# Weight chunks of a decoder layer loaded two at a time: 1 MiB transfers into a ring of pairs

## The chip, the cores and the metric

The kernel runs on the 8 cores of one Trainium2 chip, all with the same program. Its time is that of the slowest core, in microseconds (us). Each core has five engines (PE for matmuls, DVE, ACT and POOL for element-wise work, SP for issuing transfers) and 16 DMA engines that move data between its part of the HBM and its SBUF. Cores 0 to 3 are on one die, 4 to 7 on the other.

## What is computed

One decoder layer for a prompt of 256 tokens and 8 decoding sequences of 8 tokens, all in fp32. Cut to its matrix products:

```
mod = silu(c) @ w_ada + b_ada            # 2048 x 12288
u   = x * (1 + scale1) + shift1
q, k, v, f, q', k', v', g, gA, gB = split(u @ w_in)
oA  = forgetting_attention(q, k, v, f);  oB = retention(q', k', v', g)
merged = sigmoid(gA) * (oA @ w_pa) + sigmoid(gB) * (oB @ w_pb)
x   = LN(ALPHA * x + gate1 * (merged @ w_o))
a, b = split(u2 @ w_up);  h = gelu(conv3(a)) * b
x   = LN(ALPHA * x + gate2 * (h @ w_down))
```

The prompt's tokens are divided over the cores (32 each, and one decoding sequence each), and every core needs all weights, some 365 MB. The weights are what the time is about.

## The kernel before

**The stream of chunks.** All weights lie in HBM as one array `w` of 696 chunks, in the order in which they are used. A chunk is 128 partitions by `CW = 1024` fp32 columns, 512 KiB, so 4 KiB for each partition. The function `weave` sets the order: first `ada` groups and the first head's tiles, then, up to chunk 359, the tiles of the other heads (`ka`, `va`, `kr`, `vr`) with `ada`, `qr`, `qa`, `gr`, `ga` and `gb` groups between them, and from the merge on (`MERGE0`, chunk 360) `pa`, `pb`, `o`, and then `a`, `b` and `down` in turn. A tile's chunk takes 24 matmuls of 266 columns, every other chunk 4 of 512 columns.

**The way of one chunk.** SP loads it into a slot of a ring (`load`, line 477; the transfer is line 483). ACT rounds it to fp32r into one of `HI = 6` buffers `w_hi` (`split`, lines 706 to 713). DVE writes the rest, raw minus `w_hi`, as `w_lo` over the raw slot itself (line 899, through the helper of line 894). PE multiplies with both (line 1149) and counts the semaphore `used` up by one. So a slot stays taken from the issue of its load until PE is through with its chunk.

**The rings.** `RAW = 11` slots hold the chunks up to the merge; `MORE = 4` further slots lie where `x` and the paged keys lay, and join once the last head's attention is done. Each slot has its own semaphore `landed`. `LEAVES[n]` is the chunk that leaves the slot of chunk n: n - 11, from chunk 375 on n - 15. SP waits for `used` of that chunk, and its queue is strictly in order. `x` (2128 KB) is loaded behind chunk 13, `consts` (1170 KB) behind chunk 31, `few` (427 KB) behind chunk 1.

**ACT's place.** ACT and DVE work through a list (`SCHEDULE`) in which the conversion of chunk n + 4 (n + 3 from the merge on) stands ahead of the other work of chunk n: copies of results out of PSUM (`row_buf`), `u_hi`, the heads' work. ACT converts chunk n only when chunk n - 6 is used. What stands behind a conversion in ACT's queue waits when the chunk has not landed.

```
def load(n):
    if GROWN <= n < GROWN + MORE:
        is_b_taken(sp, "attend", H - 1)
    elif n >= RAW:
        chunk_used(sp, LEAVES[n])
    sp.dma_start(raw[SLOT[n]][:], a["w"][n, :, :]).then_inc(landed[SLOT[n]], 16)
```

Of the kernel before, what the change touches and what calls it, by code (L numbers as in the profile page):

```python
# [18 lines left out]
ALU = mybir.AluOpType  # L19
ACT = mybir.ActivationFunctionType  # L20
AX = mybir.AxisListType
F32 = mybir.dt.float32
# [4 lines left out]
P = 128  # L27
# [27 lines left out]


CW = 1024
RAW = 11
MORE = 4
HI = 6  # L60
LEAD = 4
# [131 lines left out]
CHUNKS = sum(u[3] for u in UNITS)  # L193
MERGE0 = next(e[1] for e in SCHEDULE if e[0] == "chunk" and e[2] == "pa")

GROWN = MERGE0 + RAW
SLOT = [n % RAW if n < GROWN else (RAW + n - GROWN if n < GROWN + MORE else None) for n in range(CHUNKS)]
for _n in range(GROWN + MORE, CHUNKS):
    SLOT[_n] = SLOT[_n - RAW - MORE]
FILLS = [SLOT[:n].count(SLOT[n]) for n in range(CHUNKS)]  # L200
LEAVES = [n - RAW if n < GROWN else n - RAW - MORE for n in range(CHUNKS)]

# [36 lines left out]
def build(nc, a):  # L239
# [3 lines left out]
    def place(name, shape, dt=F32, offset=None):  # L243
        size = -(-int(np.prod(shape[1:])) * 4 // 32) * 32
        if offset is None:
            offset = top[0]
            top[0] += size
        assert offset + size <= limit, (name, offset, size, limit)
        return nc.alloc_sbuf_tensor_at(name, shape, dt, offset=offset)
# [9 lines left out]


    raw_at = top[0]
    raw = [place(f"raw{s}", [P, CW]) for s in range(RAW)]
    w_lo = [place(f"w_lo{s}", [P, CW], F32R, offset=raw_at + s * CW * 4) for s in range(RAW)]
    w_hi = [place(f"w_hi{s}", [P, CW], F32R) for s in range(HI)]
    consts = place("consts", [P, N_CONST])
# [4 lines left out]
    x_at = top[0]  # L270
    x = place("x", [P, KD, T])
    k_past = place("k_past", [P, NPG, H * PAGE], offset=x_at)
    v_past = place("v_past", [P, NPG, H * DH], offset=x_at + NPG * H * PAGE * 4)
    for s in range(MORE):
        raw.append(place(f"raw{RAW + s}", [P, CW], offset=x_at + s * CW * 4))
        w_lo.append(place(f"w_lo{RAW + s}", [P, CW], F32R, offset=x_at + s * CW * 4))
    u_hi_at = top[0]
    u_hi = place("u_hi", [P, KD, T], F32R)
# [96 lines left out]
    with ctx:  # L375
# [6 lines left out]
        def sem(name):  # L382
            return ctx.enter_context(nc.semaphore(name))

        landed = [sem(f"landed{s}") for s in range(RAW + MORE)]
        hi_made, lo_made, used = sem("hi_made"), sem("lo_made"), sem("used")
        c_in, x_in, consts_in, few_in, small_in, idx_in = (
            sem(n) for n in ("c_in", "x_in", "consts_in", "few_in", "small_in", "idx_in"))
# [59 lines left out]
        def is_b_taken(eng, job, h):  # L448
            eng.wait_ge(b_taken, B_NO[job, h] + 1)
# [11 lines left out]
        def chunk_used(eng, n):  # L461
            eng.wait_ge(used, n + 1)
# [12 lines left out]
        @block.sync  # L475
        def _(sp):
            def load(n):

                if GROWN <= n < GROWN + MORE:
                    is_b_taken(sp, "attend", H - 1)  # L480
                elif n >= RAW:
                    chunk_used(sp, LEAVES[n])
                sp.dma_start(raw[SLOT[n]][:], a["w"][n, :, :]).then_inc(landed[SLOT[n]], 16)

            sp.dma_start(c_raw[:], a["c"]).then_inc(c_in, 16)
            for n in range(RAW):
                load(n)
                if n == 1:
                    sp.dma_start(few[:], a["few"]).then_inc(few_in, 16)
            for n in range(RAW, CHUNKS):  # L490
                load(n)
                if n == RAW + 2:
                    sp.dma_start(x[:], a["x"]).then_inc(x_in, 16)
                if n == RAW + 20:
                    sp.dma_start(consts[:], a["consts"]).then_inc(consts_in, 16)

            sp.wait_ge(conv_kept, 2 * NFF)
            sp.dma_start(a["conv"], conv_out[:]).then_inc(out_done, 16)
            for s, made in ((Y_DVE, y_made), (Y_POOL, y_made_2)):
                sp.wait_ge(made, 1)  # L500
                sp.dma_start(a["y"][:, s, :], r[:, s, :]).then_inc(out_done, 16)
            for q in range(2):
                sp.wait_ge(state_out[q], 16 * (H // 2))
            sp.wait_ge(kept_out, 3 * 16)
            sp.wait_ge(out_done, 3 * 16)
# [198 lines left out]
        def _(act):  # L704
            def copy(out, in_, scale=1.0):
                return nc.scalar.activation(out, in_, ACT.Copy, scale=scale)  # L706

            def split(n):

                if n >= HI:  # L710
                    chunk_used(act, n - HI)
                act.wait_ge(landed[SLOT[n]], 16 * (FILLS[n] + 1))
                copy(w_hi[n % HI][:], raw[SLOT[n]][:]).then_inc(hi_made, 1)

            act.wait_ge(c_in, 16)
            nc.scalar.activation(c_exp[:], c_raw[:], ACT.Exp, scale=-1.0).then_inc(c_exp_made, 1)
            split(0)
            act.wait_ge(c_silu, 3)
            act.wait_ge(cleared, 1)
            c_parts = c_hl[:, 0:KD * 4].rearrange("p (k c) -> p k c", c=4)  # L720
            copy(c_parts[:, :, 0:2], c_raw[:]).then_inc(c_hi_made, 1)
            for n in range(1, LEAD):
                split(n)

            for e in SCHEDULE:
                what = e[0]
                if what == "chunk":
                    for n in SPLITS[e[1]]:
                        split(n)
                elif what == "rows_of":  # L730

                    unit, n = e[1:], ROWS_NO[e[1:]]
# [15 lines left out]
                elif what == "tile":  # L748
                    name, h = e[1:]
                    n, t = TILE_NO[name, h], tile[name][h % 2]  # L750
# [128 lines left out]
                elif what == "norm_part":  # L879
                    norm, g = e[1:]  # L880
                    s = slice(GB * g, GB * g + GB)
# [10 lines left out]
        def _(dve):  # L892
            def tt(out, in0, in1, op):
                return nc.vector.tensor_tensor(out, in0, in1, op)  # L894

            def split(n):

                dve.wait_ge(hi_made, n + 1)
                tt(w_lo[SLOT[n]][:], raw[SLOT[n]][:], w_hi[n % HI][:].bitcast(F32), ALU.subtract).then_inc(lo_made, 1)

            def sum_of(bank):
                return bank[:, 0:GB * R].rearrange("p (k t) -> p k t", k=GB)
# [9 lines left out]
            dve.wait_ge(c_silu, 2)  # L912
            tt(c_raw[:], c_raw[:], c_exp[:], ALU.mult).then_inc(c_silu, 1)
            split(0)
            dve.wait_ge(c_hi_made, 1)
            c_parts = c_hl[:, 0:KD * 4].rearrange("p (k c) -> p k c", c=4)
# [5 lines left out]
            for n in range(1, LEAD):  # L922
                split(n)
# [6 lines left out]
            for e in SCHEDULE:  # L930
                what = e[0]
                if what == "chunk":
                    for n in SPLITS[e[1]]:
                        split(n)
                elif what == "use":
                    kind, g, unit = e[1], e[2], e[1:]
                    s = slice(4 * g, 4 * g + 4)
# [27 lines left out]
                    elif kind in ("o_out", "down_out"):  # L965
                        n = g + 4 * (kind == "down_out")
# [16 lines left out]
                elif what == "u_parts":  # L983
                    g = e[1]
                    s = slice(4 * g, 4 * g + 4)
                    dve.wait_ge(u_hi_made, g + 1)
                    tt(u_lo[:, s, :], x[:, s, :], u_hi[:, s, :].bitcast(F32), ALU.subtract).then_inc(u_lo_made, 1)
                elif what == "use3" and e[1] == "qr":
                    g = e[2]
                    s = slice(4 * g, 4 * g + 4)  # L990
# [10 lines left out]
                elif what == "use2" and e[1] in ("ga", "gb"):  # L1001
                    n = SIG_NO[e[1:]] + 1
# [39 lines left out]
                elif what == "rows":  # L1042
# [3 lines left out]
                    for c in range(3):  # L1046
                        n = P if c < 2 else NEW
# [55 lines left out]
                elif what == "norm_part":  # L1103
                    norm, g = e[1:]
                    s = slice(GB * g, GB * g + GB)
# [3 lines left out]
                elif what == "norm_mean":  # L1109
# [9 lines left out]
                    s = Y_DVE if norm else slice(0, KD)  # L1119
# [436 lines left out]
```

## Time and profile before

| | before |
|---|---|
| three runs | 1190.69, 1195.94, 1196.36 us, median 1195.94 |
| the profiled execution | 1190.69 us, span of its slowest core 1188.7 us |
| spans of the 8 cores | 1178.8 to 1188.7 us |
| granted TensorE clock, mean of each core | 0.920 to 0.953 |
| PE, DVE, ACT, POOL busy | 87%, 77%, 68%, 20% |
| moved by DMA | 374.47 MB, mean 315 GB/s |
| the weights' transfers | 696, 512.0 KB each, median 11.7 us from issue to landing |

Times in the trace are counted from the first instruction of core 2, the slowest. No engine is busy throughout, so the bound changes with the stage: it has to be read by stretches, from the share of time in which the DMA engines are busy beside that of PE.

### The profile page before, as it was taken

The page shows a single profiled execution, that of the slowest core. Times are in us where ns is not written, and L with a number is a line of the kernel's source. Part 1 is how long each engine was busy: PE and PEld are TensorE (multiplying, and loading weights), DVE is VectorE, ACT ScalarE, POOL GpSimd, SP SyncE. Part 2 cuts the span into 40 slices and gives each one's busy share as a digit, 9 for nine tenths or more (in the row PEclk, how much of TensorE's full clock was granted, in tenths as well). Part 3 has the DMA queues.
Part 4 walks back from the last instruction along what each step waited for, and adds up shares of the span by engine and source line. Part 5 has one row for each costly group of instructions (what it writes and reads, how often), then busy time and mean ns, then how long its engine had stood idle before and what let it go on. Part 6 is the DMA issues. An engine that isn't in the chain of part 4 may idle for free.

```text
span 1188.7 us, 14464 instructions; the slowest of 8 cores (1178.8 to 1188.7 us)
## 1 busy us (share of the span) xinstructions
PE 1032.2 (87%) x5098; PEld 805.7 (68%) x5098; DVE 917.3 (77%) x984; ACT 803.4 (68%) x1007; POOL 231.8 (20%) x289
## 2 busy tenths in 40 slices
PE   5578889999999999999998887699888877788877
PEld 3457578888888898989886654577665655455555
DVE  4576867787877777777789987788877877787777
ACT  4566757777766667666667777577766766676765
POOL 3032352120312020202032300221122022201210
PEclk8878989999999999999999999777778899999988
DMA  9997999999999989899999999999999999999994
GB/s 267 330 328 266 336 327 331 316 320 316 320 336 311 291 287 313 293 310 300 309 313 315 337 325 329 338 318 327 340 327 331 340 325 328 344 324 329 339 322 141
DMA packets 102827, 374.47 MB, mean 315 GB/s; under 512 B 11870, under 2 KB 12286, under 8 KB 102498
## 3 DMA queue, kind: packets, MB, share of 16 engines
q1 hardware_dynamic: 101186, 369.22, 94.4%
q0 software_dynamic: 1568, 4.32, 1.3%
q8 instruction: 41, 0.67, 0.2%
q14 instruction: 32, 0.26, 0.1%
HBM read 371.65 MB, written 1.84 MB: 314 GB/s over the span
## 4 chain that ended last, share of the span: by engine, by line
PE 54%; DMA 24%; DVE 7%; POOL 7%; ACT 4%; issue 3%; SPq 0%; ACTq 0%; POOLq 0%; DVEq 0%
PE bank L1149 52%; DMA raw<-in_w 24%; DVE w_lo L894 6%; ACT w_hi L706 3%; POOL conv_t L539 3%; POOL x L554 2%; POOL conv L539 2%; POOL a_ext L686 1%; PE bank L1155 1%; PE bank L1248 0%; DVE u_lo L894 0%; ACT u_hi L706 0%; ACT a_ext L706 0%; DVE r L894 0%; ACT row_buf L706 0%
## 5 line engine op out<-in xcount | busy, mean ns | idle before, releaser
L894 DVE TENSOR_TENSOR w_lo<-raw,w_hi 128x1024 fp32r<-128x1024 f32 x696 | 842.3, 1246 | 205.5 <-ACT w_hi L706 198.5
L706 ACT ACTIVATE w_hi<-raw 128x1024 fp32r<-128x1024 f32 x696 | 704.2, 1050 | 142.1 <-DMA raw<-in_w 120.5
L1149 PE MATMUL bank<-w_hi,rows_hl 128*128 128x512 f32 x576 | 257.0, 446 | 64.3 <-DVE w_lo L894 62.0
L1149 PE MATMUL bank<-w_lo,rows_hl 128*128 128x512 f32 x576 | 239.6, 416 | 0.0
L1149 PEld LDWEIGHTS bank<-w_hi,rows_hl 128*128 128x128 f32 x576 | 115.6, 201 | 136.8 <-DVE w_lo L894 108.1
L1149 PE MATMUL bank<-w_hi,c_hl 128*128 128x512 f32 x384 | 168.9, 440 | 33.1 <-DVE w_lo L894 24.0
L1149 PE MATMUL bank<-w_lo,c_hl 128*128 128x512 f32 x384 | 159.8, 416 | 0.0
L1149 PE MATMUL bank<-u_lo,w_hi 128*128 128x266 f32 x512 | 149.4, 292 | 10.9 <-DVE w_lo L894 10.9
L1149 PE MATMUL bank<-u_hi,w_lo 128*128 128x266 f32 x512 | 148.5, 290 | 0.0
L1149 PE MATMUL bank<-u_hi,w_hi 128*128 128x266 f32 x512 | 148.4, 290 | 0.0
L1149 PEld LDWEIGHTS bank<-w_lo,rows_hl 128*128 128x128 f32 x576 | 117.1, 203 | 17.6
L1149 PEld LDWEIGHTS bank<-w_hi,c_hl 128*128 128x128 f32 x384 | 77.6, 202 | 61.6 <-DVE w_lo L894 28.8
L1149 PEld LDWEIGHTS bank<-u_lo,w_hi 128*128 128x128 f32 x512 | 99.0, 193 | 14.6 <-issue 7.0
L1149 PEld LDWEIGHTS bank<-u_hi,w_hi 128*128 128x128 f32 x512 | 99.0, 193 | 2.0
L1149 PEld LDWEIGHTS bank<-u_hi,w_lo 128*128 128x128 f32 x512 | 98.9, 193 | 0.0
L1149 PEld LDWEIGHTS bank<-w_lo,c_hl 128*128 128x128 f32 x384 | 78.0, 203 | 14.1
L1149 PE MATMUL bank<-w_hi,h_hl 128*128 128x512 f32 x176 | 80.8, 459 | 1.0 <-DVE w_lo L894 0.7
L1149 PE MATMUL bank<-w_lo,h_hl 128*128 128x512 f32 x176 | 78.6, 447 | 0.0
L686 POOL COPY a_ext<-s_conv 128x8 f32<-128x8 f32 x11 | 9.0, 815 | 309.8 <-ACTq L807 309.8
L1149 PEld LDWEIGHTS bank<-few,row_buf 84*128 84x128 f32 x416 | 57.5, 205 | 10.0 <-ACT row_buf L706 6.2
L1149 PE MATMUL bank<-few,row_buf 84*128 84x42 f32 (+1 forms) x416 | 56.1, 288 | 3.2 <-ACT row_buf L706 3.1
L706 ACT ACTIVATE row_buf<-bank 84x512 f32<-84x512 f32 (+1 forms) x76 | 44.1, 581 | 16.3 <-PE bank L1149 16.2
(244 smaller groups left out, 821.2 us busy)
## 6 DMA issues: line engine op xcount, KB each, us to landing
raw<-in_w SPq DMA_DIRECT2D x696, 512.0 KB, 11.7
x<-in_x SPq DMA_DIRECT2D x1, 2128.0 KB, 23.2
consts<-in_consts SPq DMA_DIRECT2D x1, 1170.5 KB, 16.7
state<-in_state POOLq DMA_DIRECT2D x1, 512.0 KB, 11.3
out_ret_prompt<-state_p POOLq DMA_DIRECT2D x8, 64.0 KB, 5.4
out_ret_sample<-state POOLq DMA_DIRECT2D x1, 512.0 KB, 6.8
few<-in_few SPq DMA_DIRECT2D x1, 427.2 KB
out_kv_new<-kv_own POOLq DMA_DIRECT2D x1, 336.0 KB, 5.4
```

Source lines behind the costliest of these rows:

```text
L539: return nc.gpsimd.tensor_tensor(out, in0, in1, op)
L554: nc.gpsimd.tensor_scalar(x[:, k, s:t], x[:, k, s:t], mod[:, KD + k, col:col + 1], mod[:, k, col:col + 1], ALU.mult, ALU.add).then_inc(u_f ...
L686: nc.gpsimd.tensor_copy(a_ext[q][:, :, QP:QP + 2], s_conv[:, k, :]).then_inc(hist, 1)
L706: return nc.scalar.activation(out, in_, ACT.Copy, scale=scale)
L894: return nc.vector.tensor_tensor(out, in0, in1, op)
L1149: return nc.tensor.matmul(out, lhsT, rhs, start=start, stop=stop, skip_group_check=True)
L1155: ins = nc.tensor.transpose(out[0:m, c * P:(c + 1) * P], src[:, c * P:c * P + m], c_("ident"))
```

## The change

Two neighbouring chunks, n and n + 1 with n even, come in one transfer of 1 MiB. It lands in a tile of 128 partitions by 2 by 1024, and it raises one semaphore. In HBM its source is for each partition two runs of 4 KiB that lie 512 KiB apart. The ring has `RAW = 10` slots up to the merge, five pairs, and 14 from there on. The transfer of a pair is issued when the second chunk of the leaving pair is used, `LEAVES[n + 1]`. Nothing changes in what ACT, DVE and PE do with a chunk, apart from which semaphore ACT waits for.

```
-RAW = 11
+RAW = 10
 MORE = 4
...
-    raw = [place(f"raw{s}", [P, CW]) for s in range(RAW)]
+    raw_pair = [place(f"raw_pair{s}", [P, 2, CW]) for s in range(RAW // 2)]
+    raw = [raw_pair[s // 2][:, s % 2, :] for s in range(RAW)]
...
-        landed = [sem(f"landed{s}") for s in range(RAW + MORE)]
+        landed = [sem(f"landed{s}") for s in range((RAW + MORE) // 2)]
...
                 elif n >= RAW:
-                    chunk_used(sp, LEAVES[n])
-                sp.dma_start(raw[SLOT[n]][:], a["w"][n, :, :]).then_inc(landed[SLOT[n]], 16)
+                    chunk_used(sp, LEAVES[n + 1])
+                sp.dma_start(raw_pair[SLOT[n] // 2][:], a["w"][n:n + 2, :, :].rearrange("n p c -> p n c")
+                             ).then_inc(landed[SLOT[n] // 2], 16)
...
-            for n in range(RAW):
+            for n in range(0, RAW, 2):
                 load(n)
-                if n == 1:
+                if n == 0:
                     sp.dma_start(few[:], a["few"]).then_inc(few_in, 16)
-            for n in range(RAW, CHUNKS):
+            for n in range(RAW, CHUNKS, 2):
                 load(n)
                 if n == RAW + 2:
                     sp.dma_start(x[:], a["x"]).then_inc(x_in, 16)
...
-                act.wait_ge(landed[SLOT[n]], 16 * (FILLS[n] + 1))
-                copy(w_hi[n % HI][:], raw[SLOT[n]][:]).then_inc(hi_made, 1)
+                act.wait_ge(landed[SLOT[n] // 2], 16 * (FILLS[n] + 1))
+                copy(w_hi[n % HI][:], raw[SLOT[n]]).then_inc(hi_made, 1)
```

SP's queue where the loads first wait for `used`, and where `x` is loaded: before, from the load of chunk 10 to that of chunk 15. The number behind `raw` names the slot.

```order
L483 DMA raw_59<-in_w 128x1024
L483 DMA raw_49<-in_w 128x1024 [waits used]
L483 DMA raw_50<-in_w 128x1024 [waits used]
L483 DMA raw_51<-in_w 128x1024 [waits used]
L493 DMA x<-in_x 128x4256
L483 DMA raw_52<-in_w 128x1024 [waits used]
L483 DMA raw_53<-in_w 128x1024 [waits used]
```

And now, the same place, from the pair of chunks 8 and 9 to the pair of chunks 14 and 15.

```order
L486 DMA raw_pair_53<-in_w 128x2x1024
L486 DMA raw_pair_49<-in_w 128x2x1024 [waits used]
L486 DMA raw_pair_50<-in_w 128x2x1024 [waits used]
L497 DMA x<-in_x 128x4256
L486 DMA raw_pair_51<-in_w 128x2x1024 [waits used]
```

`x` stays behind chunk 13, with the same chunks ahead of it; ahead of it SP now waits for chunk 3 to be used, where it waited for chunk 2. Chunk 10 is now loaded after a wait, where it was loaded without one.

ACT's queue at the first copy of a result out of PSUM: before, each conversion waits for a semaphore of its own.

```order
L706 ACTIVATE w_hi_74<-raw_58 128x1024 [waits landed9,used]
L706 ACTIVATE w_hi_75<-raw_59 128x1024 [waits landed10,used]
L706 ACTIVATE w_hi_76<-raw_49 128x1024 [waits landed0,used]
L706 ACTIVATE row_buf_105<-bank 4x512 [waits used]
L706 ACTIVATE w_hi_71<-raw_50 128x1024 [waits landed1,used]
```

And now, the same instructions of ACT.

```order
L710 ACTIVATE w_hi_67<-raw_pair_53 128x1024 [waits landed4,used]
L710 ACTIVATE w_hi_68<-raw_pair_49 128x1024 [waits landed0,used]
L710 ACTIVATE w_hi_69<-raw_pair_49 128x1024 [waits landed0,used]
L710 ACTIVATE row_buf_96<-bank 4x512 [waits used]
L710 ACTIVATE w_hi_64<-raw_pair_50 128x1024 [waits landed1,used]
```

The order is the same; two conversions in a row now wait for one landing, that of both chunks. The copy stands behind the second of them.

## Rows read from the trace of the kernel before

**Rows 1.** The page: busy time of each engine, and the span in 40 slices.
```profile
PE 1032.2 (87%) x5098; PEld 805.7 (68%) x5098; DVE 917.3 (77%) x984; ACT 803.4 (68%) x1007; POOL 231.8 (20%) x289
DMA  9997999999999989899999999999999999999994
GB/s 267 330 328 266 336 327 331 316 320 316 320 336 311 291 287 313 293 310 300 309 313 315 337 325 329 338 318 327 340 327 331 340 325 328 344 324 329 339 322 141
```

**Rows 2.** Windows: stretch, its length, busy us and instructions, PEclk, DMA share, GB/s.
```profile
0.00:100.00 100.00, 60.28 (x192) 42.11 (x193) 58.73 (x64) 53.29 (x57) 30.50 (x49) 0.80 0.97 310
175.00:610.00 435.00, 433.18 (x2738) 375.74 (x2737) 335.99 (x401) 301.33 (x427) 78.47 (x78) 1.00 0.95 311
610.00:1150.00 540.00, 445.44 (x1722) 312.80 (x1721) 437.51 (x423) 379.00 (x445) 92.50 (x127) 0.89 1.00 330
```

**Rows 3.** The page: the chain that ended last, and SP's waits over the span.
```profile
PE 54%; DMA 24%; DVE 7%; POOL 7%; ACT 4%; issue 3%; SPq 0%; ACTq 0%; POOLq 0%; DVEq 0%
SPq L483 <- PE bank L1149: 814.7, 642, 10.8
```

**Rows 4.** Tile raw, 850 to 1150 us: conversions (ns, from, to) and time to landing.
```profile
L706 ACT ACTIVATE w_hi<-raw x189: 1039/1058/1064, 849.7 to 1146.7; 128x1024 fp32r<-128x1024 f32 x189
DMA to landing us min/median/max: 14.1/18.5/21.5
```

**Rows 5.** Tile raw, 230 to 600 us: the same, with DVE's part.
```profile
L706 ACT ACTIVATE w_hi<-raw x218: 1037/1046/1069, 229.4 to 599.9; 128x1024 fp32r<-128x1024 f32 x109
L894 DVE TENSOR_TENSOR w_lo<-raw,w_hi x216: 1160/1219/1774, 230.5 to 599.0; 128x1024 fp32r<-128x1024 f32 x108
...
DMA to landing us min/median/max: 3.2/6.7/10.2
```

**Rows 6.** Windows of 3 us in the first gap of the transfers, columns as above.
```profile
100.00:103.00 3.00, 3.00 (x22) 3.00 (x21) 2.01 (x2) 1.06 (x1) 0.00 (x0) 0.79 0.45 164
103.00:106.00 3.00, 3.00 (x22) 2.68 (x21) 0.73 (x3) 1.06 (x1) 0.00 (x0) 1.00 0.43 149
106.00:109.00 3.00, 3.00 (x14) 2.44 (x13) 3.00 (x3) 2.79 (x3) 0.00 (x0) 1.00 0.47 175
109.00:112.00 3.00, 3.00 (x14) 2.42 (x13) 3.00 (x4) 2.06 (x3) 0.00 (x0) 1.00 0.82 281
```

**Rows 7.** The chain from 85 to 205 us, in order: start, us, what.
```profile
84.23 1.07 ACT w_hi L706
...
86.98 5.57 POOL x L554 x8
...
133.30 8.81 DMA raw<-in_w
...
167.08 9.24 DMA raw<-in_w
```

**Rows 8.** Timeline of ACT as the last weights come in.
```profile
1169.64 1.06 ACT L706 ACTIVATE w_hi<-raw 128x1024 fp32r<-128x1024 f32 x1 [0.19 <-DMA raw<-in_w]
...
1171.62 1.04 ACT L706 ACTIVATE w_hi<-raw 128x1024 fp32r<-128x1024 f32 x1
```

**Rows 9.** Windows of 10 and 50 us, the first two while x comes in.
```profile
30.00:40.00 10.00, 5.65 (x18) 4.21 (x17) 5.14 (x6) 4.58 (x5) 0.00 (x0) 0.66 0.98 311
40.00:50.00 10.00, 4.62 (x14) 3.21 (x12) 3.71 (x4) 4.23 (x4) 0.87 (x2) 0.83 1.01 340
50.00:60.00 10.00, 7.79 (x33) 5.13 (x32) 8.22 (x9) 6.72 (x7) 2.06 (x2) 1.00 1.00 343
...
1000.00:1050.00 50.00, 42.03 (x157) 28.76 (x156) 40.73 (x38) 35.32 (x42) 5.96 (x9) 0.91 1.00 326
```

**Rows 10.** The page: transfers of the weights and of x.
```profile
raw<-in_w SPq DMA_DIRECT2D x696, 512.0 KB, 11.7
x<-in_x SPq DMA_DIRECT2D x1, 2128.0 KB, 23.2
```

**Rows 11.** Tile x, 0 to 60 us: POOL's first copy of it (ns, from, to).
```profile
L530 POOL COPY x_own<-x x1: 610/610/610, 43.1 to 43.1; 128x512 f32<-128x512 f32 x1
```

More of the change, by code:

```diff
@@ L273, in build @@
     v_past = place("v_past", [P, NPG, H * DH], offset=x_at + NPG * H * PAGE * 4)
+    for s in range(MORE // 2):
+        raw_pair.append(place(f"raw_pair{RAW // 2 + s}", [P, 2, CW], offset=x_at + s * 2 * CW * 4))
+        raw += [raw_pair[-1][:, 0, :], raw_pair[-1][:, 1, :]]
     for s in range(MORE):
-        raw.append(place(f"raw{RAW + s}", [P, CW], offset=x_at + s * CW * 4))
         w_lo.append(place(f"w_lo{RAW + s}", [P, CW], F32R, offset=x_at + s * CW * 4))
@@ L898, in split @@
                 dve.wait_ge(hi_made, n + 1)
-                tt(w_lo[SLOT[n]][:], raw[SLOT[n]][:], w_hi[n % HI][:].bitcast(F32), ALU.subtract).then_inc(lo_made, 1)
+                tt(w_lo[SLOT[n]][:], raw[SLOT[n]], w_hi[n % HI][:].bitcast(F32), ALU.subtract).then_inc(lo_made, 1)
             def sum_of(bank):
```

## The prediction

> **What bounds the kernel now.** I began with the page [rows 1]. No engine is busy throughout, while the digits of the DMA row are nearly all 9. I then cut the span into stretches at the places where these digits and PE's change [rows 2]. The reader is to see two kinds of stretch.
>
> In the first 100 us and from 610 us to the end the transfers are the bound: their share is 0.97 and 1.00. In the 540 us from 610 on they move 330 GB/s, and PE is busy for 445 of them. Between 849.7 and 1146.7 us ACT converts 189 chunks [rows 4], so one comes every 297 / 188 = 1.58 us, and 524,288 bytes in 1.58 us are 332 GB/s. A transfer there takes 18.5 us from issue to landing, 11.7 chunk times: of 15 slots some 12 are in flight. The ring is far deeper there than the transfers need.
>
> From 175 to 610 us PE is the bound: busy for 433 of 435 us, with the DMA share at 0.95 and 311 GB/s. A conversion comes every 370.5 / 217 = 1.71 us, and a landing takes 6.7 us (3.2 to 10.2) [rows 5]. That is 3.9 chunks in flight; the rest of the 11 slots hold chunks that have landed or are being worked on.
>
> The chain that ended last gives PE 54% and DMA 24%, and SP waits for `used` 642 times, 814.7 us in all [rows 3]: every load is issued at the moment its slot comes free. So the change acts in two ways only: by what the slots' number and the pairing do to the moment of issue and of landing, and by what the size does to the rate.
>
> **The cost of the issue, removed.** 348 issues on SP go away. SP sat waiting for slots for 69% of the span, so nothing comes of it. `x`, `consts` and `few` stay behind the same chunks, and no other engine's queue is touched.
>
> **The rate.** The packets stay as they are: each partition's run is 4 KiB in HBM as before. Half of the semaphore updates go. Is a larger transfer faster? The trace has one: `x`, 2128 KB in one transfer [rows 10], in at 43.1 us, when POOL's copy of it starts [rows 11]. The 10 us windows that hold it show 311 and 340 GB/s at shares of 0.98 and 1.01, the next one, of 512 KB transfers alone, 343 [rows 9]. Larger is not faster here. I take zero and keep both ends: a gain up to the 343 GB/s of that window, a loss down to the 326 GB/s of the 50 us from 1000 on. The Trainium skill says otherwise (DMA: Bandwidth & Descriptors, Measured): batch transfers to at least 1 MiB. Its reason is a cost paid once for each transfer. The time to landing of [rows 4], twelve transfers deep at a share of 1.00, shows that cost to be covered already by those behind. By the rule the sum would turn negative, which is the faster rival below.
>
> **The first 175 us.** At 100 to 112 us the transfers run dry: shares of 0.45, 0.43, 0.47 and 0.82 over 3 us each [rows 6], so (0.55 + 0.57 + 0.53 + 0.18) x 3 = 5.5 us are idle. PE works there on the first head's tiles after the chain through POOL's `x` [rows 7], every slot is taken, and SP waits. With pairs the first chunk of a pair is issued when chunk n - 9 is used, not n - 11, and the second at n - 9 of its partner, which is one use later than before. On average 1.5 chunks fewer have been loaded when the queue stands still, and 1.5 x 1.58 = 2.4 us of transfers are made up later. They are paid, since the chain comes back to the transfers at 133.30 us and at 167.08 us [rows 7]. Bounds: nothing, if PE finds enough landed afterwards, to 2 x 1.58 = 3.2 us.
>
> Each time the chain passes from a landing to the engines, the second chunk of the pair now stands behind the conversion of the first, which landed earlier before: 1.05 us of ACT [rows 5]. This also delays what stands behind it on ACT, `row_buf` and `u_hi`, from which PE's turn and POOL's modulation of `x` follow. The chain does so at 84.23, at 142.1 (133.30 + 8.81) and at 176.3 us (167.08 + 9.24) [rows 7], so 3 x 1.05 = 3.2 us; between nothing and, if it hung on the first of a pair, 3 x 1.58 = 4.7 us. Together **5.6 us** for the first stretch, 0 to 7.9.
>
> **175 to 610 us.** Here the question is whether the shorter ring makes PE wait. From the issue of an even chunk to PE's need of it, 8 chunks pass instead of 10: 8 x 1.71 = 13.7 us. Needed are the landing, 6.7 us, the second half of the transfer, 1.58, ACT 1.05 and DVE 1.22 [rows 5], with some 0.2 us between them: 10.8 us. 2.9 us remain, where 10 x 1.71 - 9.2 = 7.9 us remained. The longest landing, 10.2 us, makes it 14.3 us, 0.6 short. So most pairs are in time and a few are not. I take **2 us** for the stretch, with 0 as the lower end; the upper end is the second rival. A stall here would count in full, since PE is the bound and every wait pushes the rest back.
>
> **At 610 us.** PE hands over to the transfers. At that point the loads have run ahead of PE by 1.5 chunks less, and from there on the transfers set the pace: 1.5 x 1.58 = **2.4 us**. Nothing hides it. Its bounds are one and two chunks, 1.6 and 3.2 us.
>
> **From 610 us on.** 14 slots instead of 15 and the issue at n - 13 take up to two chunks from the 12 in flight. Ten remain where the middle stretch ran 0.95 of the time with four. The stage around the first norm, where PE stands still, has a DMA share of nearly 1 in all slices from 620 us on [rows 1], so I cost nothing there. At the end, the last two conversions start at 1169.64 and 1171.62 us [rows 8]. With one landing for both, the last one stands behind its partner: **1.1 us**, from 0 to 1.6.
>
> **The sum.** 5.6 + 2 + 2.4 + 1.1 = 11.1 us, with ends of 1.6 and 15 without the rivals. The profiled execution took 1190.69 us, which makes 1201.8. It was the fastest of the three before; their median is 1195.94, so for a median of the changed kernel I forecast 1195.94 + 11.1 = **1207 us**, 0.9% slower.
>
> **The rivals.**
> 1. *The early delays are absorbed.* PE has its work of 433 us in the middle, the stalls before 175 us vanish in waits on the `x` chain that no longer hurt, and no pair is late: 2.4 + 1.1 = 3.5 us, 1199.4 us. For it speaks that PE is busy in all of the windows of the gap [rows 6]; against it that the chain returns to the transfers twice behind them [rows 7].
> 2. *The middle stalls.* If a quarter of the 435 / 3.42 = 127 pairs comes 0.6 us late, 32 x 0.6 = 19 us are added in place of the 2: 1224 us. It needs landings near 10 us in many pairs. The median of 6.7 speaks against it; that a pair's transfers come in bursts speaks for it.
> 3. *The transfers get faster* (the other side). The place is the 540 us from 610 on. At 343 instead of 330 GB/s they take 540 x (1 - 330 / 343) = 20.5 us less, and 11.1 - 20.5 = -9.4: 1186.5 us. It decides from the rate at which the gain outweighs 11.1 us, 330 x 540 / 528.9 = 337 GB/s. Against it speaks `x` [rows 9]. This is also the case that the change does less than its name says: it may halve the transfers and leave each packet, and so the rate, as it is.
> 4. *The two halves of a pair hurt each other.* An engine now reads in turn from two places 512 KiB apart. No row of this kernel shows such reads; the lowest rate at a full share in 50 us, 326 instead of 330 GB/s, would cost 540 x (330 / 326 - 1) = 6.6 us: 1213.6 us. The Trainium skill (DMA: Bandwidth & Descriptors, Latency and other measured facts) tells of copies whose every partition row lay 512 KiB from the next: 207 GB/s, against 214 padded. By that 3% the 540 us would cost an estimated 18 us; but here neighbouring partitions stay 4 KiB apart.
>
> **How the numbers follow.** My forecast has 0.40, rival 1 0.23, rival 2 0.13, rival 3 0.17, rival 4 0.07. A measurement of this kernel can tell about 0.5% from no change, 6 us: faster is below 1190, slower above 1202. Slower take nearly all of the forecast, rivals 2 and 4 and a little of 1, 0.57. Same are rival 1, the lower end of the forecast and a part of 3, 0.28. Faster is the rest of 3, 0.15. The range goes from 1190 to 1222 us: it leaves out the larger part of rival 3 and the upper half of rival 2. The forecast's own range is 1198 to 1211.
>
> **What the profile after would show.** The rate from 610 to 1150 us stays at 329 to 332 GB/s with a share of 1.00 (337 or more would make me wrong towards faster). Landings in that stretch stay near 18 us. From 100 to 115 us the transfers are idle for 2 to 3 us more than 5.5. PE's share from 175 to 610 us stays above 0.98; if PE waits there for DVE's `w_lo` by more than 5 us in all, rival 2 is at work. ACT's conversions come in twos behind one wait for DMA, and the last landing is followed by two of them. What would make the prediction wrong above all is a changed rate, as 1% of it is worth 5 to 8 us, more than any single term of the sum.

## The result, and the profile after

| | before | after |
|---|---|---|
| median (12 runs each) | 1195.48 us | 1212.56 us |
| ratio of after to before | | 1.0141, 95% interval 1.0103 to 1.018 |
| profiled execution, span of the slowest core | 1188.7 us (core 2) | 1207.8 us (core 5) |
| weights' transfers | 696 of 512 KB | 348 of 1024 KB |

The change makes the kernel slower by 1.4%, some 16.9 us. The medians are of all 12 runs; the ratio leaves out the runs in the chip's second, slower state, with a lower granted clock on some cores, one before and two after. The page after begins with these lines; they answer to [rows 1] and [rows 10].

```profile
PE 1022.5 (85%) x5098; PEld 792.1 (66%) x5098; DVE 913.1 (76%) x984; ACT 799.3 (66%) x1007; POOL 226.4 (19%) x289
DMA  9997997999999999988999999989999999999993
GB/s 272 331 320 238 315 303 242 303 327 326 314 340 297 310 311 287 310 272 297 316 315 315 340 330 333 337 266 343 322 335 337 325 343 323 335 340 324 340 330 137
...
raw_pair<-in_w SPq DMA_DIRECT2D x348, 1024.0 KB, 11.6
x<-in_x SPq DMA_DIRECT2D x1, 2128.0 KB, 16.0
```

No engine has more work than before. In the row of GB/s two early slices have fallen: the fourth from 266 to 238, and the seventh, 180 to 210 us, from 331 to 242.

The windows after, with the columns of [rows 2]; the last row is the stretch of [rows 4].

```profile
0.00:100.00 100.00, 58.49 (x190) 40.64 (x191) 56.97 (x63) 51.51 (x57) 30.08 (x49) 0.85 0.97 308
175.00:610.00 435.00, 427.47 (x2673) 369.74 (x2672) 329.35 (x393) 298.18 (x415) 67.38 (x71) 0.99 0.93 304
610.00:1150.00 540.00, 435.68 (x1759) 305.06 (x1758) 431.60 (x424) 370.01 (x443) 93.69 (x125) 0.93 0.99 328
...
850.00:1150.00 300.00, 237.76 (x886) 159.86 (x885) 232.35 (x206) 202.58 (x237) 47.41 (x72) 0.92 1.00 332
```

Where the transfers are the bound they move what they moved: 332 GB/s at a share of 1.00. So the time was not lost to the rate. To find the place, I took pieces of the chain of waits that are the same work in both kernels, with the same number of matmuls. The chain before, in order (start, us, what):

```profile
192.27 10.51 PE bank L1149 x64
...
589.42 18.27 PE bank L1149 x120
612.91 10.41 PE bank L1149 x52
...
770.35 12.45 PE bank L1149 x48
```

And after:

```profile
204.89 10.49 PE bank L1153 x64
...
603.42 18.27 PE bank L1153 x120
626.92 10.41 PE bank L1153 x52
...
787.30 11.88 PE bank L1153 x48
```

The differences are 12.6 us at about 192 us, 14.0 at 589, 14.0 at 613, 17.0 at 770, and 19.1 at the end (1207.8 - 1188.7). Two thirds of the loss is there before PE's long stretch begins; that stretch adds 1.4 us, and all that follows it 5.1.

These are the slowest cores alone, core 2 before and core 5 after, and within one execution the cores differ by as much as is to be measured. The three matmuls straight behind the piece of 64 (`consts,va`) are a mark that every core passes. Here are the earliest and the latest core, before (cores 6 and 5) and after (cores 1 and 6):

```profile
L1155 PE MATMUL bank<-consts,va x3: 272/273/273, 196.5 to 196.7; 128*128 128x128 f32 x2, 128*10 128x128 f32 x1
L1155 PE MATMUL bank<-consts,va x3: 272/272/273, 206.9 to 207.2; 128*128 128x128 f32 x2, 128*10 128x128 f32 x1
...
L1159 PE MATMUL bank<-consts,va x3: 272/272/273, 210.2 to 210.5; 128*128 128x128 f32 x2, 128*10 128x128 f32 x1
L1159 PE MATMUL bank<-consts,va x3: 272/272/273, 215.6 to 215.8; 128*128 128x128 f32 x2, 128*10 128x128 f32 x1
```

The mean of the eight cores is 201.8 us before and 212.6 after: 10.8 us, of 18.6 by which the mean of the eight spans has grown. So the larger part of the loss is early by this reading too, but it is nearer to 60% than to two thirds.

The chain after in the first 210 us shows how it came about.

```profile
109.19 9.48 DMA raw_pair<-in_w
...
141.69 11.30 DMA raw_pair<-in_w
...
157.79 0.02 issue
157.81 0.37 SPq L486
158.18 12.23 issue
170.40 10.91 DMA raw_pair<-in_w
...
183.77 9.75 PE bank L1153 x56
```

SP issues a pair at 157.81 us and the next one only at 170.40, and that one takes 10.91 us to land. PE's timeline shows its last matmul before that landing and its first one after:

```profile
177.91 0.40 PE L1153 MATMUL bank<-w_lo,rows_hl 128*128 128x512 f32 x1
183.77 0.59 PE L1153 MATMUL bank<-u_lo,w_hi 128*128 128x266 f32 x1 [5.46 <-DVE w_lo L898]
```

So PE sits idle for 5.5 us at that place. By the order of `weave` it is the pair of chunks 86 and 87. Its slots come free with chunk 77, the second one of the first head's `va`, which PE can use only after POOL's work on `x`. Before, chunk 86 went into the slot of chunk 75, the last of an `ada` group, used ahead of that wait: it was issued at 151.72 us, and only the load of chunk 87 stood still, until 162.54.

Not all of the 12.6 us arise here. PE takes up chunk 76 at 156.82 us before (the first line) and at 162.74 after:

```profile
156.82 8.77 PE bank L1149 x48
...
162.74 0.59 PE L1153 MATMUL bank<-u_lo,w_hi 128*128 128x266 f32 x1 [4.96 <-DVE w_lo L898]
```

So 5.9 us were lost by then, and this place adds 6.7. The window from 157 to 170 us, before:

```profile
157.00:170.00 13.00, 13.00 (x70) 12.10 (x71) 9.00 (x10) 8.17 (x12) 8.68 (x9) 0.78 1.00 326
```

and after:

```profile
157.00:170.00 13.00, 8.04 (x51) 7.55 (x50) 8.34 (x7) 7.65 (x9) 10.85 (x13) 0.87 0.84 279
```

The transfers run dry there for a second time, where before they had a share of 1.00. The low seventh slice is a third gap, behind this one: SP issues a pair at 178.33 us and the next at 192.72. The window from 190 to 205 us, after:

```profile
190.00:205.00 15.00, 14.36 (x93) 12.28 (x93) 6.37 (x11) 8.21 (x14) 6.08 (x10) 1.00 0.50 167
```

PE is busy for 14.36 of 15 us in it, so here this gap costs little. The first gap, that of [rows 6], looks like this after:

```profile
100.00:103.00 3.00, 3.00 (x22) 3.00 (x21) 2.45 (x3) 1.30 (x2) 0.00 (x0) 0.80 0.08 29
103.00:106.00 3.00, 3.00 (x24) 2.71 (x23) 0.53 (x3) 1.09 (x2) 0.00 (x0) 1.00 0.00 0
106.00:109.00 3.00, 3.00 (x15) 2.43 (x14) 3.00 (x3) 2.03 (x3) 0.00 (x0) 1.00 0.74 220
```

From 100 to 106 us next to nothing is moved.

### The profile page after: what moved, and what is told of

It is laid out like the page before. It is cut to its first block, busy times and chain, and to the rows that moved or that the text cites. A ratio compares the mean times of both kernels' runs of the same rounds, so it can differ in the third digit from the quotient of the medians.

```text
span 1207.8 us, 14116 instructions; the slowest of 8 cores (1198.1 to 1207.8 us)
## 1 busy us (share of the span) xinstructions
PE 1022.5 (85%) x5098; PEld 792.1 (66%) x5098; DVE 913.1 (76%) x984; ACT 799.3 (66%) x1007; POOL 226.4 (19%) x289
## 2 busy tenths in 40 slices
DMA packets 97256, 374.42 MB, mean 310 GB/s; under 512 B 6302, under 2 KB 6718, under 8 KB 96930
## 4 chain that ended last, share of the span: by engine, by line
PE 51%; DMA 28%; POOL 7%; DVE 6%; ACT 4%; issue 4%; ACTq 0%; POOLq 0%; SPq 0%; DVEq 0%
PE bank L1153 50%; DMA raw_pair<-in_w 28%; DVE w_lo L898 4%; ACT w_hi L710 3%; POOL conv_t L543 3%; POOL conv L543 1%; POOL x L558 1%; POOL a_ext L690 1%; PE bank L1159 1%; PE bank L1252 0%; DVE r L898 0%; DVE u_lo L898 0%; ACT a_ext L710 0%; ACT u_hi L710 0%; PE bank L1349 0%
## 5 line engine op out<-in xcount | busy, mean ns | idle before, releaser
L898 DVE TENSOR_TENSOR w_lo<-raw_pair,w_hi 128x1024 fp32r<-128x1024 f32 x696 | 839.0, 1246 | 242.6 <-ACT w_hi L710 237.9
L710 ACT ACTIVATE w_hi<-raw_pair 128x1024 fp32r<-128x1024 f32 x696 | 698.6, 1050 | 216.4 <-DMA raw_pair<-in_w 198.5
L1153 PE MATMUL bank<-w_hi,rows_hl 128*128 128x512 f32 x576 | 252.6, 439 | 76.3 <-DVE w_lo L898 74.6
L1153 PE MATMUL bank<-w_lo,rows_hl 128*128 128x512 f32 x576 | 233.4, 405 | 0.0
L1153 PEld LDWEIGHTS bank<-w_hi,rows_hl 128*128 128x128 f32 x576 | 111.5, 194 | 151.4 <-DVE w_lo L898 117.4
L1153 PEld LDWEIGHTS bank<-w_lo,rows_hl 128*128 128x128 f32 x576 | 112.4, 195 | 16.9
L1153 PEld LDWEIGHTS bank<-u_lo,w_hi 128*128 128x128 f32 x512 | 99.6, 195 | 22.3 <-DVE w_lo L898 11.5
L1153 PEld LDWEIGHTS bank<-few,row_buf 84*128 84x128 f32 x416 | 55.0, 198 | 12.3 <-ACT row_buf L710 8.7
L710 ACT ACTIVATE row_buf<-bank 84x512 f32<-84x512 f32 (+1 forms) x76 | 44.0, 579 | 11.5 <-PE bank L1153 11.1
```

The source lines that it names most:

```text
L1153: return nc.tensor.matmul(out, lhsT, rhs, start=start, stop=stop, skip_group_check=True)
```

## The experiments

Theory A: the loss is the moment of issue, measured in chunks ahead of PE's need. Theory B: it is that both chunks of a pair land together. Theory C: it is the transfers themselves. In the table, "piece" is the start of the piece of 64 matmuls of the chain shown above (192.27 us before), on the slowest core of one execution each. "Mark" is by how much the mean of the eight cores passes the mark behind that piece later than before (201.8 us). It is the safer of the two, as the piece moves by several us with the core that happens to be the slowest. The rate is that from 850 to 1150 us. The three groups of runs (four, four, three) were each timed beside the kernel before, so ratios are compared, not times. For ring12_single the chain does not run through that piece.

| kernel | ratio to before (95%) | piece, us | mark, us | GB/s |
|---|---|---|---|---|
| changed kernel | 1.0141 (1.0103 to 1.018) | 204.89 | +10.8 | 332 |
| ring10_single | 1.0053 (1.0037 to 1.0069) | 198.77 | +3.2 | 332 |
| pair_issue | 1.0108 (1.0087 to 1.0129) | 199.12 | +4.1 | 333 |
| pair_landing | 1.006 (1.0042 to 1.0078) | 199.72 | +4.7 | 333 |
| pair_8k_rows | 1.006 (1.004 to 1.008) | 201.13 | +6.0 | 341 |
| late_pair_4k | 1.0011 (0.9953 to 1.0069) | 194.14 | +0.1 | 334 |
| late_pair_8k | 0.9888 (0.9817 to 0.9958) | 193.59 | +1.2 | 341 |
| ring12_single | 0.9978 (0.9926 to 1.0031) | | -0.6 | 334 |
| six_pairs_8k | 0.9899 (0.9834 to 0.9964) | 193.05 | -0.2 | 341 |
| six_pairs_4k | 1.0069 (1.0043 to 1.0095) | 197.40 | +2.7 | 334 |
| five_pairs_hi5 | 1.0175 (1.0152 to 1.0197) | 203.63 | +8.7 | 334 |
| six_pairs_8k_again | 0.9944 (0.9929 to 0.996) | 192.85 | -0.8 | 339 |

**One slot less, nothing paired.**

```
-RAW = 11
+RAW = 10
```

> The kernel before with ten slots instead of eleven up to the merge and fourteen from there on, each chunk still in its own transfer with its own semaphore, issued when chunk n - 10 (n - 14) is used. Theory A (the loss is the later issue: a load now waits for a chunk that PE uses one or two places later, which is dear where PE stands still in the first 190 us): a part of the loss, 5 to 9 us over the kernel before, mostly before 190 us. Theory B (the loss is that both chunks of a pair land together, so ACT starts late and its queue is held up): 0 to 2 us. Theory C (the 1 MiB transfers themselves run slower or leave the engines idle at their ends): 0 to 2 us.

0.5% slower, 6.3 us: the size that theory A has. The place is so only in part: by the mean of the cores 3.2 us are lost at the mark, of 5.7 by which the spans have grown.

**Issue in pairs, transfers of 512 KiB.**

```
-RAW = 11
+RAW = 10
...
-                    chunk_used(sp, LEAVES[n])
+                    chunk_used(sp, LEAVES[n | 1])
```

> As the run with ten single slots, but the loads of chunks n and n + 1 are both issued when the second chunk of the leaving pair is used, as in the changed kernel; the two are still transfers of 512 KiB with a semaphore each. It differs from the changed kernel only by the size of the transfer and the common landing. Theory A: nearly all of the changed kernel's loss, 12 to 17 us over the kernel before. Theory B: 0 to 3 us over the run with ten single slots. Theory C: the same, so the changed kernel stays over 10 us slower than this one.

1.1% slower, 12.9 us: three quarters of the changed kernel's loss, with neither the size nor the common landing. That is within the 12 to 17 us of theory A, and the last 4 us are not clear of the two intervals. But the mark lies only 4.1 us late, where the changed kernel's lies 10.8. So up to there theory A alone is not enough. The mean of the spans has grown by 11.5 us, so 7.4 come behind the mark, as in the changed kernel 7.8 do.

**Landing in common, eleven slots.**

```
+                act.wait_ge(landed[SLOT[n | 1]], 16 * (FILLS[n | 1] + 1))
                 act.wait_ge(landed[SLOT[n]], 16 * (FILLS[n] + 1))
```

> The kernel before, eleven slots and single transfers issued as before; only ACT waits, ahead of the conversion of an even chunk, for the landing of its odd neighbour too. Theory A: 0 to 4 us over the kernel before, the 1.05 us of ACT at a few places in the first 190 us. Theory B: most of the loss, 10 us or more. Theory C: 0 to 4 us.

0.6% slower, 7.2 us, more than theory A gave and less than theory B. As I read it, the two theories are one seen from PE: an even chunk is of use once its partner has landed, and the partner is issued one use later. For PE this is much like one slot less, and the mark lies 4.7 us late, as against 3.2 with ten single slots. In the changed kernel the pair is issued at n - 9, and the even chunk must also wait for a second half. That the two prices add up is argued: at the mark 4.1 + 4.7 = 8.8 us of the 10.8, in all 12.9 + 7.2 = 20.1 us where 16.9 are measured.

**Runs of 8 KiB in HBM.** The changed kernel, its weights laid out pair by pair.

```
-                sp.dma_start(raw_pair[SLOT[n] // 2][:], a["w"][n:n + 2, :, :].rearrange("n p c -> p n c")
+                sp.dma_start(raw_pair[SLOT[n] // 2][:], a["w"][n // 2, :, :, :]
...
+    return w.reshape(CHUNKS // 2, 2, P, CW).swapaxes(1, 2)
```

> The changed kernel with the weights laid out in HBM so that the two chunks of a pair lie side by side for each partition: one run of 8 KiB instead of two runs of 4 KiB that lie 512 KiB apart. Issue and landing are as in the changed kernel. Theory A: the rate does not depend on it, so within 3 us of the changed kernel, and 330 GB/s as before in the second half. Theory C in the form that the two places 512 KiB apart hurt each other: 7 us or more faster than the changed kernel, with 335 GB/s or more in the second half.

It is 0.8% or 9.6 us faster than the changed kernel by the ratios, and the rate in the last third is 341 GB/s. Its packets and that window:

```profile
DMA packets 52712, 374.42 MB, mean 312 GB/s; under 512 B 6302, under 2 KB 6718, under 8 KB 7842
...
850.00:1150.00 300.00, 245.59 (x916) 170.11 (x915) 237.48 (x211) 208.06 (x244) 47.44 (x72) 0.88 1.00 341
```

The changed kernel has 97256 packets and the kernel before 102827. Theory A expected nothing here, and was wrong in this. But the form of theory C named there is not confirmed either: with two runs of 4 KiB apart the changed kernel has 332 GB/s beside 331 before, so these do not hurt; the run of 8 KiB is a gain of its own. Half of it comes early: the mark lies 4.8 us ahead of the changed kernel's. Longer runs in transfers of one chunk were not tried.

**Pairs from the merge on.** Eleven single slots up to chunk 369, then seven pairs, in these slots:

```
+PAIR0 = MERGE0 + 10
+PAIR_SLOTS = [11, 13, 7, 9, 0, 2, 4]
+SLOT = [n % RAW if n < PAIR0 else PAIR_SLOTS[(n - PAIR0) // 2 % 7] + n % 2 for n in range(CHUNKS)]
```

> Up to chunk 369 the kernel before, eleven slots and single transfers; from chunk 370 on pairs of 1 MiB in seven pairs of slots, two runs of 4 KiB for each partition, as in the changed kernel. Theory A (the loss comes of issue and landing up to the merge, and a step of some 5 us at the merge): the first 190 us as before, in all 3 to 7 us over the kernel before, 10 us or more under the changed one. If instead the paired transfers cost time throughout the stretch in which the transfers are the bound, 10 us or more over the kernel before.

> As the run with pairs from chunk 370 on, but with the two chunks of each of these pairs side by side in HBM, one run of 8 KiB for each partition. If the longer run is what raised the rate in the second half (341 beside 331 to 333 GB/s from 850 to 1150 us in the runs so far), this kernel moves 338 GB/s or more there and is 8 to 13 us faster than its twin with 4 KiB runs, some 1184 to 1190 us, faster than both kernels. If the gain came from elsewhere (the way the early chunks lie, chance), it is within 4 us of its twin.

The times of this group scatter, so the intervals are wide. Of the 16 times of the kernel before that enter the ratios, seven lie at 1190 to 1196 us and nine at 1203 to 1208, and five of the six of late_pair_8k are of the lower kind, so its ratio of 0.9888 flatters it. The fastest of each are 1190.14 us before, 1193.78 with 4 KiB and 1183.98 with 8 KiB, 0.5% under the kernel before. With 4 KiB no difference from the kernel before is measured, and the 3 to 7 us of theory A are not excluded either. The mark lies 0.1 and 1.2 us late, and the twins' rates are 334 and 341 GB/s in one and the same schedule:

```profile
850.00:1150.00 300.00, 242.16 (x893) 165.19 (x892) 234.14 (x208) 205.42 (x240) 45.75 (x70) 0.89 1.00 334
```

```profile
850.00:1150.00 300.00, 239.92 (x902) 158.96 (x901) 236.64 (x210) 209.05 (x245) 48.63 (x74) 0.94 1.00 341
```

The first line is the twin with 4 KiB, the second that with 8 KiB. Pairing where twelve slots are in flight cost 1.6 us by the mean of the cores' spans, in one execution; by the ratio, between a gain of 0.5% and a loss of 0.7%.

**Twelve single slots.** `RAW = 12`, and `HI = 5` for the room.

> The kernel before with twelve slots instead of eleven up to the merge and sixteen from there on; the room comes from w_hi, five buffers instead of six. Theory A (each slot less costs some 5 us up to the merge, each slot more gives a part of it back): 1 to 5 us faster than the kernel before, unless ACT, which may now be only five chunks ahead of PE, takes it back. If the number of slots is not what counts, the same as before.

No difference can be measured. Whether a twelfth single slot helps stays open.

**Six pairs.** The changed kernel with a deeper ring, first with runs of 8 KiB:

```
-RAW = 10
+RAW = 12
...
-HI = 6
+HI = 5
```

> The pairs with runs of 8 KiB throughout, in six pairs of slots up to the merge and eight from there on (w_hi has five buffers instead of six). The first chunk of a pair is issued when chunk n - 11 is used, as in the kernel before. Theory A: the 9 us that the five pairs with 8 KiB runs have lost by chunk 99 shrink to 3 to 5, the common landing alone, and in all it is 4 to 8 us faster than the five pairs with 8 KiB runs, 1192 to 1197 us. If the later issue is not the cause, it is within 3 us of them.

1% faster than the kernel before in this scattered group, 0.6% (0.9944) when it was run again, and the mark lies where it did. I had expected 1192 to 1197 us; five of its runs took 1179.87 to 1184.42. Three further runs take this apart.

> The changed kernel with six pairs of slots up to the merge and eight from there on, and five buffers w_hi for the room; two runs of 4 KiB for each partition as in the changed kernel. Theory A (what counts is how many chunks ahead of PE's need a pair is issued): a pair is issued at n - 11 again, the 11 to 12 us that the changed kernel had lost by chunk 99 shrink to 0 to 2, and in all it is 12 us or more faster than the changed kernel, within 4 us of the kernel before. If the common landing or the size were the cause, it stays 8 us or more over the kernel before.

> The changed kernel with five buffers w_hi instead of six and nothing else: the part of the six pairs that is not the ring. Theory A: within 4 us of the changed kernel, 13 to 20 us over the kernel before. If the smaller w_hi is what helps the six pairs, it is faster than the changed kernel by 8 us or more.

> The six pairs with runs of 8 KiB once more, beside their twin with runs of 4 KiB on the same chip. If the longer run raises the rate by 2% where the transfers are the bound (340 beside 333 GB/s), it is 8 to 14 us faster than the twin with 4 KiB runs and 8 to 14 us faster than the kernel before, 1180 to 1186 us.

Five buffers `w_hi` alone do not help: 1.0175, and the mark 8.7 us late. With the sixth pair the ratio falls to 1.0069 and the mark to 2.7. So one pair more is worth 1.1%, 12.6 us, in a kernel otherwise the same. But it is not within the 4 us of the kernel before that theory A expected: it is 8.2 us over it, which just meets the 8 us that I had named for the common landing or the size as the cause. So the depth of the ring is the larger part, and something of the pairing stays with the pair issued at n - 11 again; that this is the common landing's price is argued, not shown. The longer run is worth the step from 1.0069 to 0.9944, 14.9 us, 3.5 of them by the mark. Against the kernel before that makes 6.7 us, less than the 8 to 14 expected. The same window as above in the changed kernel's ring, now of six pairs with 4 KiB:

```profile
157.00:170.00 13.00, 11.70 (x65) 11.01 (x66) 9.30 (x11) 8.48 (x11) 10.04 (x11) 0.76 1.01 322
```

The second gap is gone. Last, the window with runs of 8 KiB and six pairs, the faster version, at 1185.18 us beside 1190.66 before:

```profile
850.00:1150.00 300.00, 240.87 (x905) 160.67 (x904) 237.01 (x212) 209.03 (x246) 47.53 (x72) 0.94 1.00 339
```

## Why the prediction was right, and where it was off

The direction, and the reason given for it, held: slower, by the issue and the landing of the chunks and not by their rate. The size was too small, 11.1 us for 16.9: 1212.56 us lies above the forecast's own 1198 to 1211. It lies in the range of 1190 to 1222 only because that was drawn wide for rivals 2 and 4, neither of which came about; that is luck. Point by point:

- **The rate, taken as zero: right.** 332 GB/s from 850 to 1150 us, 331 before; over the eight cores 332 to 335, and 331 to 332 before. I had named 329 to 332 for 610 to 1150; it is 328, and 329 from 624 to 1164, about the same work. Rival 3 did not come about. The Trainium skill's rule to batch transfers to 1 MiB (DMA: Bandwidth & Descriptors, Measured) brought nothing here, as the rates of 332 and 331 GB/s show. The turning point that I had worked out for rival 3, 337 GB/s, was too low: with runs of 8 KiB the rate is 341, and pair_8k_rows is still 0.6% slower than the kernel before. By my formula 341 in place of 332 would be 540 x (1 - 332 / 341) = 14.3 us; measured are 9.6, and the loss to be made up was 16.9 and not 11.1.
- **Rival 4, the halves 512 KiB apart:** not seen, neither here nor in the twins. The 3% of the Trainium skill's table on row pitch (the same page, Latency and other measured facts) has no counterpart in this kernel: 332 GB/s beside 331.
- **The first 175 us, 5.6 us, bounds 0 to 7.9: the step that failed.** Measured are 12.6 on the slowest cores and 10.8 by the mean of the cores, both outside its bounds. I priced each use by which a load is later at 1.58 us, the pace of the transfers, as if PE used chunks at an even pace. At chunks 76 and 77 it does not: PE stands still for `x`, and chunk 86, issued ahead of this wait at 151.72 us before, is issued behind it at 170.40. That is 18.7 us later, 5.9 of them lost already. I looked only for the gap that the trace of before already had. The second one, at 157 to 170 us, had a share of 1.00 before and opened with the change; the landing of 10.91 us behind it then lay bare, and 6.7 us were lost. The other 5.9 us lie ahead of it, around the gap I did name and the landings at 109.19 and 141.69 us, and no run takes them apart. In that gap the share from 100 to 109 us is 0.27 on average instead of 0.45. From 100 to 115 us the transfers are idle for 1.4 us more than before on the slowest cores and for 3.0 by the mean of the cores; I had named 2 to 3. Both halves of the term were too small: the late issue, 2.4 us, costs 4.1 by the mark in pair_issue, and the common landing, 3.2 us, costs 4.7 in pair_landing.
- **1.05 us for each passage from a landing to the engines:** no run isolates this part of the common landing. At the first passage the chain's piece `POOL x` behind it started 0.5 us later (87.45 us, 86.98 in [rows 7]).
- **175 to 610 us, 2 us: about right.** The chain gives 14.0 - 12.6 = 1.4. ACT now waits for transfers there, and PE does not feel it:

```profile
ACT w_hi L710 <- DMA raw_pair<-in_w: 58.2, 58, 6.8
...
PE bank L1153 <- DVE w_lo L898: 6.1, 3, 5.5
```

  These are the waits of ACT and of PE from 175 to 610 us (in all, times, longest). The 5.5 us among PE's is the stall at 183.77, the tail of the early loss; so my sign for rival 2, more than 5 us, went off for a reason that I had not thought of.
- **The merge, 2.4 us, bounds 1.6 to 3.2: near in size.** 17.0 - 14.0 = 3.0, on the slowest cores of single executions. By the mean of the eight cores the lag grows by 4.2 us from `w_lo` of chunk 359 to that of chunk 450 (DVE makes them in the order of the chunks), above the bounds.
- **The end and the rest, 1.1 us:** 19.1 - 17.0 = 2.1 us. I had said landings would stay near 18 us from 850 on; they take 16.4, as fewer are in flight, and nothing comes of it.

```profile
DMA to landing us min/median/max: 12.1/16.4/18.4
```

## What to carry to other kernels

Before a ring of buffers is made shorter or coarser, ask for each place where the consumer stands still which load is then waiting for a slot, and whose use frees it; an average pace priced this too low here, and the gap need not be visible yet. A pair costs two slots of lead and a landing in common, so it wants a deeper ring: one pair more gave back 1.1% here and left 0.7%. In the late stage, with twelve of 15 slots in flight, no cost could be measured. If the aim is the rate, a longer run for each partition helped here, and a larger transfer did not.

## What the runs showed of the hardware

Transfers of twice the size with the same runs of 4 KiB moved the same (331 and 332 GB/s with all eight cores loading). What I had not expected is that runs of 8 KiB moved 339 to 341 GB/s beside 334 in the two pairs of twins that differ in nothing else (late_pair and six_pairs), some 2%. All of these were transfers of 1 MiB. What in the DMA engines or the HBM makes the difference the runs do not tell. Reading in turn from two places 512 KiB apart cost nothing that can be seen (332 GB/s beside 331).
